# Splitting weights one unit further ahead, and reordering small steps, in a two-layer streaming encoder

### Which function is being tuned?

```python
# layer 0
z, xbc, dt_raw = split(x @ w_in)
xbc = silu(causal_conv4(xbc, prev, conv_w) + conv_b)          # x, B, C of 8 groups
y, h = ssd_scan(x * dt, dt * A, B, C, h0)                     # per group
y = y + d_skip * x
g = y * silu(z)
gg = g * rsqrt(mean(g * g over the group's 256 columns) + eps)
out0 = (gg * norm_w) @ w_out
# layer 1
u, v = split(gelu(x @ w_in1 + b_in1))
v = layer_norm(v, ln_g, ln_b)                                 # gain, then shift
out1 = (u * (tril(w_s) @ v + b_s)) @ w_out1
```

### What was edited?

From group 3 on the two splitters run `SLOTS - 1` = 5 units ahead. GpSimd computes the inverse root of a group's mean square ahead of the next group's decay masks. VectorE signals the evacuation of a group's turned x in three steps, so that the products of the scan's state wait for two of its three parts, and the transpose of y for all. The scaling by the inverse root moves, for the last two groups, to ScalarE. In layer 1 the rows with the shift of `v` are spread one unit later each, and the first half of the spatial product runs two units later.

```diff
+def lead(g):
+    return SLOTS - 1 if g > 2 else LEAD
...
     for g in range(1, GROUPS):                # GpSimd
-        decay_masks(g)
         if g > 1:
             invert_rms(g - 2)
+        decay_masks(g)
         final_state(g - 1)
...
     def turn_group(g):                        # TensorE
-        wait(pe, S["x_evac"], 2 * g)
+        wait(pe, S["x_evac"], 3 * g)
...
     def state_group(g):
-        pe.wait_ge(S["x_evac"], 2 * g + 2)
+        pe.wait_ge(S["x_evac"], 3 * g + 1)
         mm(m.ps[:, 2, 0:P], a[:, 0, PRE:T], m.c_act[:, g % 2], start=True, stop=True).then_inc(S["cb_done"], 1)
         pe.wait_ge(S["btok_ready"], g + 1)
+        pe.wait_ge(S["x_evac"], 3 * g + 2)
         wait(pe, S["hf_ready"], g)
...
     def turn_y(g):
         pe.wait_ge(S["normed"], g + 1)
+        pe.wait_ge(S["x_evac"], 3 * min(g + 2, GROUPS))
...
-            if h == 0 and k in (3, 5):
-                half = (k - 3) // 2
+            if h == 0 and k in (4, 6):
+                half = (k - 4) // 2
                 pe.wait_ge(S["v_scaled"], 2 * half + 2)
                 v_rows(R_VSHIFT, S["v_shift"], (half,))
+            if h == 1 and k == 1:
+                spatial(0)
             if h == 1 and k == MID:
                 turn_uv(0)
-        spatial(h)
+    spatial(1)
...
     def evacuate(g, j):                       # ScalarE
         if g > 0:
-            weights.upto(GU * g + j + LEAD)
+            weights.upto(GU * g + j + lead(g))
...
+    def scale(g):
+        act.wait_ge(S["rms_inverted"], g + 1)
+        f(m.y[:, g % 2], m.y[:, g % 2], ACT.Copy, scale=m.inv_rms[:, g:g + 1]).then_inc(S["normed"], 1)
...
     turned_group(GROUPS - 1)
+    scale(GROUPS - 2)
     weights.upto(U_OUT + 6)
     round_y(GROUPS - 2)
     weights.upto(U_OUT + 8)
     square_y(GROUPS - 1)
     weights.upto(U_OUT + 10)
+    scale(GROUPS - 1)
     round_y(GROUPS - 1)
...
-            last = tt(m.xw[:, chunks]..., x, w, ALU.mult)                       # VectorE, turned_group
+            tt(m.xw[:, chunks]..., x, w, ALU.mult).then_inc(S["x_evac"], 1)
             if half == 1:
                 x = heads_of(m.ps[:, 3, GW:2 * GW])
                 tt(heads_of(m.xdt[:, :]), x, spread(m.dtok[:, 0, NCH - 1, h], HD), ALU.mult)
-                last = tt(heads_of(m.xsd[:, :]), x, spread(m.drow[:, h], HD), ALU.mult)
-            last.then_inc(S["x_evac"], 1)
+                tt(heads_of(m.xsd[:, :]), x, spread(m.drow[:, h], HD), ALU.mult).then_inc(S["x_evac"], 1)
...
-            weights.upto(u + 1 + LEAD)        # VectorE, and in all five such calls of its loop
+            weights.upto(u + 1 + lead(g))
...
     weights.upto(U_OUT + 2)
-    scale(GROUPS - 2)
     state_group(GROUPS - 1)
     weights.upto(U_OUT + 3)
     rest_y(GROUPS - 2)
     weights.upto(U_OUT + 4)
     output_group(GROUPS - 1)
     gate(GROUPS - 1)
-    weights.upto(U_OUT + 6)
-    scale(GROUPS - 1)
```

More of the change, by code:

```diff
@@ L997, in silu_z @@
     def silu_z(g):
-        weights.upto(GU * g + 4 + LEAD)
+        weights.upto(GU * g + 4 + lead(g))
         act.wait_ge(S["unit_done"], GU * g + 6)
@@ L1035, in scalar_program @@
         silu_z(g - 1)
-        weights.upto(GU * g - 1 + LEAD)
+        weights.upto(GU * g - 1 + lead(g))
         if g > 1:
@@ L1039, in scalar_program @@
         silu(n - 2)
-        weights.upto(GU * g + LEAD)
+        weights.upto(GU * g + lead(g))
         silu(n - 1)
@@ L1047, in scalar_program @@
         turned_group(g - 1)
-        weights.upto(GU * g + 1 + LEAD)
+        weights.upto(GU * g + 1 + lead(g))
         silu(n)
@@ L1220, in turned_group @@
             w = m.w_tok[:, chunks, h].unsqueeze(3).to_broadcast([P, 2, HPG, HD])
-            last = tt(m.xw[:, chunks].rearrange("p c (h d) -> p c h d", d=HD), x, w, ALU.mult)
+            tt(m.xw[:, chunks].rearrange("p c (h d) -> p c h d", d=HD), x, w, ALU.mult).then_inc(S["x_evac"], 1)
             if half == 1:
@@ L1321, in vector_program @@
         u, n = GU * g, 4 * g
-        weights.upto(u - 1 + LEAD)
+        weights.upto(u - 1 + lead(g))
         conv(n - 1)
-        weights.upto(u + LEAD)
+        weights.upto(u + lead(g))
         if g == 1:
@@ L1338, in vector_program @@
         if g < GROUPS - 1:
-            weights.upto(u + 2 + LEAD)
+            weights.upto(u + 2 + lead(g))
         else:
@@ L1345, in vector_program @@
         if g < GROUPS - 1:
-            weights.upto(u + 3 + LEAD)
+            weights.upto(u + 3 + lead(g))
             conv(n + 2)
-            weights.upto(u + 4 + LEAD)
+            weights.upto(u + 4 + lead(g))
     conv(TILES - 1)
```

### What did one profiled run look like?

One profiled execution on the slowest core, in us unless ns is written; L12 is line 12 of the kernel. 1 busy time (PEld: TensorE's weight loads), 2 busy tenths in 40 slices (PEclk: granted clock), 3 DMA queues, 4 the chain that ended last, 5 costly groups with the idle time before them and its releaser, 6 DMA issues.

```text
span 531.3 us, 7517 instructions; the slowest of 8 cores (529.7 to 531.3 us)
## 1 busy us (share of the span) xinstructions
PE 518.1 (98%) x2615; PEld 435.6 (82%) x2615; DVE 465.6 (88%) x679; ACT 370.7 (70%) x501; POOL 116.9 (22%) x144
## 2 busy tenths in 40 slices
PE   8999999999999999999999999999999999999995
PEld 7788889898989898877788888888778888888884
DVE  4698969797979797999999897989999899989796
ACT  5595656565656565776599788839767839979780
POOL 1084643434343434223140000020100020000000
PEclk9999999999999999999999999999999999999998
DMA  8799934343434443499999999999999999999911
GB/s 246 201 315 334 349 138 133 126 134 124 136 122 124 136 140 119 127 299 334 342 312 333 347 331 312 348 338 309 343 334 311 332 342 336 323 336 341 318 60 39
DMA packets 38612, 133.18 MB, mean 251 GB/s; under 512 B 5248, under 2 KB 5760, under 8 KB 38512
## 3 DMA queue, kind: packets, MB, share of 16 engines
q1 hardware_dynamic: 37696, 130.04, 75.3%
q0 software_dynamic: 880, 2.67, 1.9%
HBM read 130.55 MB, written 2.15 MB: 250 GB/s over the span
## 4 chain that ended last, share of the span: by engine, by line
PE 79%; DVE 13%; DMA 3%; SPq 2%; issue 2%; POOL 1%; ACT 0%; DVEq 0%; ACTq 0%; POOLq 0%
PE ps L587 40%; PE ps L511 20%; DVE wlow L1160 7%; PE ps L569 3%; DMA mask<-mask 3%; PE ps L553 2%; PE ps L629 2%; PE ps L734 2%; DVE acc L1206 2%; PE ps L797 2%; PE ps L827 1%; PE ps L711 1%; PE ps L747 1%; POOL mv L428 1%; DVE wider_low L1160 1%
## 5 line engine op out<-in xcount | busy, mean ns | idle before, releaser
L1160 DVE TENSOR_TENSOR wlow<-wraw,wh 128x1024 fp32r<-128x1024 f32 x188 | 220.8, 1227 | 6.3 <-ACT wh L939 6.2
L939 ACT ACTIVATE wh<-wraw 128x1024 fp32r<-128x1024 f32 x190 | 191.6, 1064 | 16.5 <-PE ps L629 7.8
L511 PE MATMUL ps<-xs,wh 128*128 128x512 f32 x384 | 94.0, 394 | 0.0
L511 PEld LDWEIGHTS ps<-xs,wh 128*128 128x128 f32 x384 | 71.2, 188 | 15.2 <-DVE xs L1166 0.2
L1206 DVE SCALAR_TENSOR_TENSOR acc<-raw,conv_w,acc 128x512 f32<-128x512 f32 (+1 forms) x96 | 62.9, 656 | 3.0 <-ACT acc L969 0.4
L587 PE MATMUL ps<-wh,nh 128*128 128x512 f32 x192 | 60.3, 397 | 0.8 <-ACT nh L1085 0.8
L587 PE MATMUL ps<-wh,nl 128*128 128x512 f32 x192 | 59.0, 391 | 0.0
L1160 DVE TENSOR_TENSOR wider_low<-wider,wh 128x1024 fp32r<-128x1024 f32 x48 | 56.4, 1222 | 2.3 <-ACT wh L939 2.1
L587 PE MATMUL ps<-wh,kh 128*128 128x512 f32 x176 | 56.4, 393 | 0.0
L587 PE MATMUL ps<-wh,kl 128*128 128x512 f32 x176 | 55.7, 389 | 0.0
L939 ACT ACTIVATE wh<-wider 128x1024 fp32r<-128x1024 f32 x49 | 49.4, 1066 | 8.4 <-PE ps L587 5.0
(11 more groups left out here) (188 smaller groups left out, 759.0 us busy)
## 6 DMA issues: line engine op xcount, KB each, us to landing
wraw<-wstream SPq DMA_DIRECT2D x191, 512.0 KB, 17.9
wider<-wstream SPq DMA_DIRECT2D x49, 512.0 KB, 18.2
xr<-x SPq DMA_DIRECT2D x8, 256.0 KB, 6.7
h<-ssm_in POOLq DMA_DIRECT2D x8, 128.0 KB, 5.5
out_ssm_out<-hf POOLq DMA_DIRECT2D x8, 128.0 KB, 4.7
xtok<-x_tok SPq DMA_DIRECT2D x1, 512.0 KB, 7.6
wst<-w_spatial SPq DMA_DIRECT2D x1, 512.0 KB, 10.8
out_v_rows<-v POOLq DMA_DIRECT2D x1, 512.0 KB, 8.0
```

The source lines that it names most:

```text
L511: return mm(m.ps[:, b, :], w[:, k * P:(k + 1) * P], x[:, k, :], start=first, stop=last)
L939: f(m.high(u), m.landed(u), ACT.Copy).then_inc(S["w_hi"], 1)
L1160: tt(m.low(u), m.landed(u), m.high(u), ALU.subtract).then_inc(S["w_lo"], 1)
```

### What were the times without the change?

| | before |
|---|---|
| median of the timed runs | 534.16 us |
| the profiled execution's own time | 533.05 us |
| its span | 531.3 us |
| spans of the eight cores | 529.7 to 531.3 us |
| granted TensorE clock, mean | 0.997 |
| TensorE busy | 518.1 us (98%) |
| VectorE busy | 465.6 us (88%) |
| ScalarE busy | 370.7 us (70%) |
| GpSimd busy | 116.9 us (22%) |

### What was predicted before the run?

TensorE, busy 98% of the span, was taken to bound the kernel. Waits of 1.5 + 0.5 + 0.4 = 2.4 us, net 2.2 us after some came back, led to a forecast of 531.5 us, between 529.8 and 533.3.

### Did it help?

The edit saved 0.61% of the run time.

The changed kernel took 529.99 us (median of 15 runs, 528.83 to 533.34), the kernel before 533.61 us beside it; the ratio is 0.9939, with a 95% interval from 0.9925 to 0.9953, so about 3.3 us (2.5 to 4.0).

The account below looks back on a forecast made before the run.

Parts of the forecast that it names:

- the sum of the prediction: Waits on TensorE's path: 1.5 + 0.5 + 0.4 = 2.4 us gained, a little given back, net 2.2 us.
- TensorE bounds the kernel, and only its waits can be won: Whole kernel: TensorE is busy 98% of the span, so the change wins only where it waits; nothing in the eight groups.
- The first two waits: SSD output product: TensorE's waits of 1.5 us for the first unit's low part and 0.5 us for turned x go.
- about 0.2 us coming back: Units after the output product: TensorE arrives about 2 us sooner at a busy VectorE, so a little of 2.4 us returns.
- One cause for both: Last group: VectorE, late after standing 2.48 us for the inverse root, splits the first output unit only at 225.05 us.
- The state products wait for less, and the scalings move to ScalarE: SSD output: no wait for the last two small evacuations shrinks the x wait; two 0.35 us scalings move off VectorE.
- The later v shift: Layer 1: shifting v later should remove TensorE's 0.4 us wait for the scaled v.
- The way to a slower kernel: Tail: ScalarE, standing for the roots, holds up high parts and TensorE loses more than it gained, for about 536 us.

### Why was the prediction right in the whole and short in one term?

The time came out at 529.99 us against 531.5 us, inside the range of 529.8 to 533.3 us, near its lower end; the change is within 2%, as forecast. The gain was about 3.3 us where the sum of the prediction had 2.2 us net. (The forecast of 531.5 us lies 2.7 us below the median of 534.16 us that it started from, where its own sum of 2.2 us would have given 532.0 us: a slip of half a microsecond toward the result, which is luck. The kernel before, timed again beside the changed one, took 533.61 us.)

**Main cause.** VectorE, which splits the weights' low parts, was late at two places, and TensorE stood for it. At the SSD output product a fifth unit of lead of the two splitters together with the inverse root computed ahead of the decay masks brought 1.74 us when nothing else was changed; the whole change gained 1.71 us there. At the v and u units the later shift rows of v together with the later first half of the spatial product brought 1.43 us when nothing else was changed, and the whole change gained the same there. The two stretches make up 3.14 us of the 3.26 us.

**TensorE bounds the kernel, and only its waits can be won: right.** Six stretches, together some 428 us, stayed within 0.1 us of what they were.

**The first two waits, at the output product's first unit and ahead of the state products, 1.5 and 0.5 us with about 0.2 us coming back: right in the sum, in part by luck.** TensorE reached the state products 2.03 us sooner after the output product's start, and 0.32 us of that came back further on; 1.71 us remained against 1.8 us. But by the starts of the matmuls on core 0, at the usual spacing of about 0.23 us, the two waits had cost 1.66 and 0.67 us, 2.33 us in all, and 0.30 us of it stayed: TensorE then stood at the second half of the first unit for ScalarE's evacuation of z (0.57 us idle on the weight-load rows), a wait that the longer one had hidden and that the prediction does not have.

**One cause for both, VectorE's 2.48 us of standing for the root: half right.** With the root alone moved ahead, the output stretch fell by only 0.62 us, since VectorE then stood 2.39 us further on in the same group for ScalarE's copy of a projection, and the wait ahead of the state products kept its 0.5 us. With the fifth unit of lead alone, VectorE still standing 2.47 us for the root, it fell by 1.15 us. The two add up to 1.77 us, against 1.74 us together: the larger part came from the lead, and the root's idle time was not a price that TensorE paid in full.

**The state products wait for less, and the scalings move to ScalarE: not what shortened it.** These are the state products' wait for two of three parts of the turned x, and the last two scalings by the root. With only the lead and the root changed the output stretch was as short (28.27 us) as in the whole change (28.30 us). They moved 0.29 us from one wait to others.

**The later v shift removes 0.4 us: this step failed, in its size and in its cause.** Its size was the idle time that the matmul rows show. A matmul's row lasts 389 ns while the next one starts 228 ns later, so a row covers the first part of any gap behind it. The weight-load rows of core 0 showed three waits there, of 0.83, 0.55 and 0.54 us, 1.92 us in all, where the matmul rows showed one of 0.41 us; the kernel gained 1.43 us. In the kernel with only the shift rows later a single wait stood there, 1.21 us on the matmul rows, 1.64 us on the weight loads, and it cost 1.45 us against the kernel with the spatial product later too (23.74 against 22.29 us): the price lies between the two rows. The starts of the matmuls give it: beyond the usual spacing the three waits delayed them by 0.56, 0.29 and 0.29 us, and the work started behind each wait ran 0.10 to 0.11 us longer than in the kernel without the waits, 1.4 to 1.5 us in all. The Trainium skill, on the page Perfetto Trace Analysis, section Identifying the Most-Contended Engine, says that the busy share of the matmuls is not a good measure of how close TensorE is to its roofline, because its pipelined instructions look smaller in the trace, and names the busy share of the weight loads as one of two measures to use instead. In this trace the shares were 98% by matmuls and 82% by weight loads; neither moved with the 3.3 us won, so the waits had to be read one by one, and the second and third appeared on the weight-load rows alone.

In its cause, the step named the later shift alone. That alone was worth 0.0 us: the time saved at the shift rows was spent standing at the spatial product (1.64 us idle on the weight loads instead of 0.54 us), which needs a later point of the same VectorE chain. The spatial product's move, which the prediction left out, was worth 0.38 us alone; 1.43 us came only with both.

**The way to a slower kernel, ScalarE held up in the tail by the roots that it now waits for: did not happen.** ScalarE stood 0.27 us for the root of the last group before its scaling, and the rows of the first LayerNorm still came 1.71 us sooner.

### What carries over to other kernels?

Where matmuls overlap, look for TensorE's waits on its weight-load rows, as the matmul rows may not show them at all, and size each by how much later the matmuls start than at their usual spacing; here idle time on the matmul rows was too little and idle time on the weight loads too much. Where one paced chain releases several steps in turn, moving the early steps alone may only lengthen the wait at the last, as it did here; follow the chain to its last reader and move that too. And when a wait of a helper engine is removed, ask what it will stand for next: 2.48 us less of standing for the root passed on only 0.62 us here, while splitting one unit further ahead was worth 1.15 us by itself.

### What did the hardware show beside that?

The slowest core of the profiled execution lost time early on, to two waits and to the granted clock behind them. Windows of core 5 of the changed kernel (PE, PEld, DVE, ACT and POOL busy, granted clock, DMA share, GB/s):

```profile
31.00:32.00 1.00, 0.13 (x2) 0.10 (x1) 1.00 (x2) 0.99 (x1) 1.00 (x1) 1.00 0.94 305
...
33.00:34.00 1.00, 0.25 (x3) 0.14 (x2) 0.96 (x4) 1.00 (x3) 1.00 (x2) 0.99 1.01 397
34.00:35.00 1.00, 1.00 (x5) 1.00 (x6) 0.96 (x2) 1.00 (x2) 1.00 (x2) 0.50 1.03 401
...
37.00:38.00 1.00, 1.00 (x9) 1.00 (x9) 1.00 (x3) 0.98 (x2) 1.00 (x2) 0.81 1.18 324
```

TensorE stood 0.87 and 0.75 us in two waits close together, for a low weight part and for a bank; from 34 us on the granted clock was at the lower of its two levels, 1.2 GHz, until some point between 37 and 38 us, with TensorE busy throughout. On core 6 one split of a low part took far longer than its kin,

```profile
420.33 3.41 DVE L1175 TENSOR_TENSOR wider_low<-wider,wh 128x1024 fp32r<-128x1024 f32 x1
```

against 1.22 us for the others, and TensorE, left standing 1.44 us behind it at the LayerNorm, went down to 1.2 GHz too:

```profile
427.00:430.00 3.00, 1.48 (x5) 1.04 (x6) 2.86 (x8) 1.78 (x4) 0.00 (x0) 0.95 1.03 344
430.00:433.00 3.00, 3.00 (x11) 2.30 (x9) 2.96 (x7) 0.38 (x1) 0.00 (x0) 0.50 0.97 347
433.00:436.00 3.00, 3.00 (x15) 2.47 (x15) 1.55 (x3) 1.05 (x3) 0.00 (x0) 0.98 0.95 325
```

The stretch from the third LayerNorm's rows to the last took 98.39 us on that core against 95.1 to 95.2 us on the other seven: over 3 us for a wait of 1.44 us. Each struck one core of eight, while the metric is the slowest: six cores were done within 527.8 us, these two took 530.5 and 529.5 us. Why the split took so long is not known.
